# Down rows of the third to fifteenth expert in two loads instead of three

## What was changed

The down rows of the third to fifteenth expert come in two loads, pairs 0 to 2 (24 KB per partition, as before) and pairs 3 to 10 (64 KB per partition); before there were three, of 24, 32 and 32 KB. The second is issued after TensorE has used the second up quarter. It counts on `land_d[1]` alone, so `land_d[2]` no longer moves in the loop, and TensorE's waits for it become constants.

```diff
@@ next_loads
                 sp.wait_ge(gate_used, e * 4 + 4)
                 down(e, 0)
-                sp.wait_ge(up_used, e * 4 + 1)
-                down(e, 1)
                 sp.wait_ge(up_used, e * 4 + 2)
-                down_rows(e, DOWN_GROUPS[2][0], FT, land_d[2])
+                down_rows(e, DOWN_GROUPS[1][0], FT, land_d[1])
@@ expert, on TensorE
                 for g, (i0, i1) in enumerate(DOWN_GROUPS):
                     if first:
                         pe.wait_ge(land_d[g], (48, 48, 32, 16)[g])
-                    elif g == 3:
-                        pe.wait_ge(land_d[g], 48 if last else 32)
+                    elif g >= 2:
+                        pe.wait_ge(land_d[g], (48, 32)[g - 2] + (16 if last else 0))
                     else:
-                        pe.wait_ge(land_d[g], e * 16 + (64, 64, 32)[g])
+                        pe.wait_ge(land_d[g], e * 16 + 64)
```

## The computation

```python
aff = softmax((xt @ w_router), axis=-1)
gate, idx = lax.top_k(aff.T, cap)
xe = jnp.take(xt, idx, axis=0)
# w_gate, w_up: (16, 1024, 2816)    w_down: (16, 2816, 1024)
hid = silu(einsum('ecd,edf->ecf', xe, w_gate)) * einsum('ecd,edf->ecf', xe, w_up)
ye = einsum('ecf,efd->ecd', hid, w_down) * gate[..., None]
out = zeros_like(xt).at[idx.reshape(-1)].add(ye.reshape(-1, D))
```

## The kernel as it stood

| | |
|---|---|
| time, median of 3 runs | 1785.69 us (1785.31 to 1785.84) |
| profiled execution, its own time | 1786.09 us |
| its span | 1784.3 us |
| TensorE matmuls busy | 1660.0 us, 93% of the span |
| VectorE, ScalarE busy | 513.5 us, 300.3 us |
| bytes moved by DMA | 638.74 MB, 358 GB/s over the span |
| chain that ended last | TensorE 59%, DMA 38% |

### Its profile

The page is one execution under the profiler, slowest core; times in us unless marked ns, Lnnn a source line. Parts: engine busy times, 40 slices in busy tenths (PEclk is TensorE's granted clock), DMA queues, the critical chain, the costliest instruction groups (busy, mean ns, idle before and its releaser), DMA issues.

```text
span 1784.3 us, 19113 instructions
## 1 busy us (share of the span) xinstructions
PE 1660.0 (93%) x7934; PEld 778.2 (44%) x7934; DVE 513.5 (29%) x978; ACT 300.3 (17%) x644; POOL 56.6 (3%) x91
## 2 busy tenths in 40 slices
PE   6999999999999999898988989898988989898997
PEld 4767777778863333332323232332323232333332
DVE  4575647765771111010101011010101011011041
ACT  2543354563331000000000000000000000000100
POOL 3110000021000000000000000000000000000000
PEclk9999999999999999999999999999999999999999
DMA  9962233237599999999999999999999999999997
GB/s 352 357 229 101 78 127 102 85 111 256 219 388 420 396 427 431 435 430 432 431 436 423 435 432 430 436 432 434 433 428 427 435 430 435 433 429 435 426 427 314
DMA packets 58527, 638.74 MB, mean 358 GB/s; under 512 B 5232, under 2 KB 5416, under 8 KB 36208
## 3 DMA queue, kind: packets, MB, share of 16 engines
q1 hardware_dynamic: 54736, 629.83, 84.3%
q0 software_dynamic: 3744, 8.26, 1.5%
HBM read 634.17 MB, written 3.90 MB: 358 GB/s over the span
## 4 chain that ended last, share of the span: by engine, by line
PE 59%; DMA 38%; ACT 1%; DVE 1%; issue 0%; SPq 0%; POOL 0%; POOLq 0%; ACTq 0%; DVEq 0%
PE banks L1395 25%; DMA ring<-in_w_exp_gate 19%; PE banks L969 18%; DMA ring<-in_w_exp_up 17%; PE banks L1530 3%; PE banks L1377 2%; PE banks L967 2%; DMA ring<-in_w_exp_down 2%; PE banks L920 1%; PE banks L1159 1%; PE banks L978 1%; PE banks L1180 1%; PE banks L965 1%; PE banks L1116 1%; PE banks L1090 1%
## 5 line engine op out<-in xcount | busy, mean ns | idle before, releaser
L1395 PE MATMUL banks<-ring,O 128*64 128x512 f32 (+1 forms) x2844 | 636.1, 598 | 75.5 <-DMA ring<-in_w_exp_gate 53.5
L1395 PEld LDWEIGHTS banks<-ring,O 128*64 128x64 f32 x2844 | 199.0, 139 | 515.3 <-issue 414.2
L1530 PE MATMUL banks<-ring,O 128*64 128x512 f32 x1400 | 304.6, 593 | 7.5 <-ACT O L1871 6.7
L2437 DVE TENSOR_TENSOR X<-X,banks 128x512 f32<-128x512 f32 x90 | 61.9, 688 | 612.5 <-PE banks L1377 612.5
L969 PE MATMUL banks<-slot_parts,X_parts 128*128 128x512 f32 x672 | 191.1, 405 | 0.0
L1530 PEld LDWEIGHTS banks<-ring,O 128*64 128x64 f32 x1400 | 101.6, 137 | 199.3 <-issue 193.5
L969 PEld LDWEIGHTS banks<-slot_parts,X_parts 128*128 128x128 f32 x672 | 119.8, 188 | 32.3 <-issue 10.7
L1866 ACT ACTIVATE O<-banks 128x512 f32<-128x512 f32 (+1 forms) x48 | 23.7, 563 | 645.2 <-PE banks L1395 645.2
L1995 DVE TENSOR_TENSOR slot_parts<-ring,slot_parts 128x512 fp32r<-128x512 f32 x168 | 106.2, 695 | 13.7 <-ACT slot_parts L1585 13.2
L969 PE MATMUL banks<-slot_parts,H_parts 128*128 128x512 f32 x384 | 106.9, 391 | 0.0
L1585 ACT ACTIVATE O<-banks 128x128 f32<-128x128 f32 (+3 forms) x51 | 22.4, 439 | 495.1 <-PE banks L1306 388.8
(11 more groups left out here) (348 smaller groups left out, 1176.4 us busy)
## 6 DMA issues: line engine op xcount, KB each, us to landing
ring<-in_w_exp_up SPq DMA_DIRECT2D x26, 5632.0 KB, 28.2
ring<-in_w_exp_down SPq DMA_DIRECT2D x26, 4096.0 KB, 24.9
ring<-in_w_exp_gate SPq DMA_DIRECT2D x13, 5632.0 KB, 27.6
ring<-in_w_exp_gate SPq DMA_DIRECT2D x13, 4224.0 KB, 26.3
ring<-in_w_exp_down SPq DMA_DIRECT2D x15, 3072.0 KB, 22.5
ring<-in_w_in SPq DMA_DIRECT2D x16, 2048.0 KB, 8.7
ring<-in_w_exp_up SPq DMA_DIRECT2D x8, 2816.0 KB, 23.1
N<-in_w_exp_gate SPq DMA_DIRECT2D x15, 1408.0 KB, 30.4
```

The lines of the kernel that those rows point to most:

```text
L1395: x = pe.matmul(banks[64 * w:64 * w + 64, 3 * m + b, 0:(i1 - i0) * P], xeT[:, 2 * (k % 4) + k // 4, :], w4[:, w, i0 * P:i1 * P], start=(k ...
L1530: x = pe.matmul(banks[64 * w:64 * w + 64, (4 if last else 6) + dc, :], hidT[:, i, 64 * w:64 * w + 64], rows[:, w, dc * BANK:(dc + 1) * BAN ...
L2437: dve.tensor_tensor(dst, dst, banks[:, 3 + n % 3 if spread or last else 6 + n % 2, :], ALU.add).then_inc(acc_done, 1)
```

## Timing with the edit

The kernel needs nearly the same time, 0.26% more.

| | before | after |
|---|---|---|
| time, median of 15 runs each | 1785.39 us (1784.76 to 1786.20) | 1789.80 us (1788.72 to 1792.99) |
| ratio to before | | 1.0026 (95% interval 1.0019 to 1.0033) |
| profiled execution, its own time and span | 1786.09, 1784.3 us | 1791.63, 1789.8 us |
| TensorE matmuls busy | 1660.0 us | 1659.9 us |
| bytes moved by DMA | 638.74 MB | 638.74 MB |

The changed kernel is slower by 4.4 us, or 0.26%: small, but clear of the spread. TensorE's busy time and the bytes are the same.

What follows compares the result with a forecast made beforehand. The prediction took the DMA queue to bound the experts' stage; the new stall summed to zero at the end, minus perhaps 0.1 us for each of 13 issues saved, giving 1785.3 us, range 1783 to 1788.

Steps and rivals of the forecast that it cites:

- the queue does not run dry: Experts' stage: when the held back 64 KB load goes out, the DMA queue still has some 8.7 us of work.
- a new stall in the down products: Before an expert's fourth pair of down rows: TensorE waits about 5.3 us, until the whole joint load has landed.
- the 4.5 us wait for gate rows that vanishes: After an expert's down products: the 4.51 us wait for the next gate rows goes, leaving TensorE 0.8 us late.
- the following waits for gate (1.67) and up (0.93) take that up: In the next expert's gate and up products: waits of 1.67 and 0.93 us absorb TensorE's remaining 0.8 us of lateness.
- the sum for the end, zero: At the kernel's end: the stall adds nothing, minus perhaps 0.1 us for each of 13 issues saved.
- 64 KB rows that move worse: In the joint down loads: 3% slower on 19.7 us, thirteen times, about 1793 us; slower by over 0.2% had chance 0.09.
- the 0.1 that was forecast: In each of 13 experts: one DMA issue fewer saves perhaps 0.1 us.

## Afterwards

### Why the prediction was wrong

**The main cause.** In the fifteenth expert TensorE, not the DMA queue, sets the pace, as no wait follows its down products, and the joint landing of eight pairs of down rows makes it stand still there. With the two loads in this expert alone the kernel took 1790.76 us against 1785.31 of the kernel before beside it; with two loads in the twelve others and three in this one, 1784.34 us. The stall is 5.65 us, and the lower clock behind it costs 2.9 us more in the profiled execution (64 products in 16.75 us, not 13.9). 8.7 us late, less 1.5 us of a later wait for up rows, 0.8 us of waits in the last down products and some 0.9 us more, as the products around these waits now run in one piece, leaves the 5.5 us by which the profiled spans differ. The last weights have landed by 1775 us in both kernels; only TensorE is late.

**Right: the queue does not run dry.** It was forecast that the held back rows join a queue with 8.7 us of work and land when they did before. With three loads, the second issued as late as in the change, the kernel took 1785.57 us, ratio 1.0001 (0.9992 to 1.0010). In the changed kernel ten experts take 80.05 us each.

**Right: a new stall in the down products, taken up in the middle.** Forecast were 5.3 us; the middle experts show 4.8, against the 4.5 us wait for gate rows that vanishes. Twelve such stalls, 58 us in all, were in the kernel that took 1784.34 us, and cost nothing.

**The step that failed: "the following waits for gate (1.67) and up (0.93) take that up", counted for all thirteen experts.** This was read from two experts in the middle and carried to the fifteenth unseen; the sum for the end, zero, rests on it. Its down products are followed by no wait at all in the kernel before: at 1698.25 TensorE goes on with the next expert's gate rows at once. Two things in the code and the trace fit that. The sixteenth expert's gate rows come in quarters with a semaphore each, so that it can start on 22 KB per partition (a DMA of 2816.0 KB in the trace) where the others wait for 44 (5632.0 KB); at 432 GB/s the half that it need not wait for is an estimated 6.7 us, more than the wait of 4.64. (A quarter of the ring is 22 KB; the description ahead of the prediction, which has 44, is wrong by a factor of two.) And the fifteenth has 16 more products that spread two rows, 3.98 us, on both sides of its last gate quarter, so that TensorE comes to the later rows later. Which of them matters more was not tried. The end of a loop has to be read by itself: the chain of waits of the kernel before has TensorE, but for 1.5 us of ScalarE, from 1622.54 to 1737.82, and a stall on that stretch goes to the end, less the few waits behind it.

**A term left out: the clock.** The sum took a stall as its own length. In the profiled changed kernel the stall of 5.65 us made the down products 8.7 us longer. With the stall filled by needless products of its own length, the kernel took 1788.16 us against 1790.25 for the changed kernel beside it. In the kernel before, 48 gate products behind a wait of 4.51 us took 12.88 us, and 96 products of the same shape with no wait before them 20.05 us; that was the sign of it. In the middle experts the term changes sides only: the gate products lose it (11.74 to 10.11 us) and the down products gain it (the last 64 take 16.86 us, not 13.9).

**The rival that was named, 64 KB rows that move worse, did not happen.** The DMA rate over ten experts is 432 GB/s in both kernels. The 0.07 us per expert that is won is near the 0.1 that was forecast, without a row behind it, for the issue saved; over the twelve experts it makes 0.8 us, and the kernel with only these twelve changed measured 1.0 us less than before, with a ratio whose interval (0.9985 to 1.0003) still holds 1.

### What to carry to other kernels

This loop, bound by the DMA queue, forgave stalls of TensorE in its middle turns, but not in its last one. So for each stall that a change makes, look in the trace of before at the waits that follow it in the first, a middle and the last turn, and count it in full where none follows. When loads are joined, compare the time at which the first bytes are wanted with the time at which the last ones land. And price a stall of TensorE of some microseconds with the slower products behind it: here 5.65 us of wait became 8.7 us.

### What the runs showed of the hardware

- Behind a stand of 5.67 us the granted clock was 0.57 on the mean of the next five microseconds (0.50 in another execution); with 24 small products in its place it was 1.00, and 64 products took 13.95 us instead of 16.22. The rows of the run that was filled:

```profile
1690.00:1695.00 5.00, 5.00 (x26) 1.00 1.01 433
```

and of the unfilled one beside it:

```profile
1690.00:1695.00 5.00, 5.00 (x14) 0.57 1.00 428
```

  The Trainium skill ("TensorE: Matmul & The Clock Gate", "Part 1: The HAM clock gate") gives an idle TensorE half its clock, 1.2 GHz, until it has been busy again; the two rows agree.

- A row of 64 KB per partition moves as one packet, like one of 32 KB. Of the packets over ten experts,

```profile
DMA packets 10078, 345.90 MB, mean 432 GB/s; under 512 B 1120, under 2 KB 1120, under 8 KB 1120
```

  10078 less 1120 are 8958, for 70 loads of 128 rows (8960), ten of them with rows of 64 KB. The small ones are 16 for each load. Before there were 11520 packets, 1280 of them small, for 80 loads.
- A needless 128x128 fp32 product is on record as two matmuls and took 0.23 us, half as much again as the 0.15 us for each of the 11 transposes (1.61 us) of hidden rows.
